# Rounding eight weight tiles per layer on ScalarE instead of VectorE

## The diff under test

A tile that takes the ring place of one of mixer C's query or gate slots (`qC`, `gC`) is now rounded on ScalarE. That is eight tiles per layer, sixteen in all. The tiles behind the other slots with a sigmoid (`fC`, `oA`, `gB` and the mixers' gates) stay on VectorE. The waits and counts follow from `hi_engine`.

```diff
 def hi_engine(c):
 
-    return "dve" if c >= RING and sigmoids(SLOTS[(c - RING) % NSLOT]) else "act"
+    behind = SLOTS[(c - RING) % NSLOT]
+    return "dve" if c >= RING and sigmoids(behind) and behind[1] not in ("qC", "gC") else "act"
```

## The computation

```python
z = x @ w_in                       # column groups: mixers A, B, C, D
# mixer C: q_c, f_c, i_c, g_c (heads of 128 columns)
kc = (1 - lbh) * sigmoid(-f_c);  log_f = log1p(-min(kc, GATE_CLAMP))
hC, S = gla_chunked(silu(q_c), kc, i_c, log_f, S0)
yC = silu(g_c) * head_rms(hC, norm_c)
...
mix = sum_n(gates_n * (y_n @ w_branch[n])) @ w_out
h = layer_norm(ALPHA * x + mix)
x = layer_norm(ALPHA * h + relu(h @ w_up)**2 @ w_down)
```

## Baseline

| what | before |
| --- | --- |
| median of 3 runs | 1564.02 us |
| profiled execution: time, span | 1562.96 us, 1561.1 us |
| TensorE (PE) busy | 1504.1 us (96%) |
| VectorE (DVE) busy | 1017.2 us (65%) |
| ScalarE (ACT) busy | 666.3 us (43%) |
| GpSimd (POOL) busy | 893.4 us (57%) |
| roundings on ScalarE, L640 | 258, mean 1056 ns |
| roundings on VectorE, L869 | 104, mean 731 ns |
| subtractions on GpSimd, L619 | 362, mean 2426 ns |

### Profiler output for the unedited kernel

One profiled execution on the slowest core, in us unless ns is written; L12 is line 12 of the kernel. 1 busy time (PEld: TensorE's weight loads), 2 busy tenths in 40 slices (PEclk: granted clock), 3 DMA queues, 4 the chain that ended last, 5 costly groups with the idle time before them and its releaser, 6 DMA issues.

```text
span 1561.1 us, 26002 instructions
## 1 busy us (share of the span) xinstructions
PE 1504.1 (96%) x10298; PEld 1450.8 (93%) x10298; DVE 1017.2 (65%) x1949; ACT 666.3 (43%) x1222; POOL 893.4 (57%) x387
## 2 busy tenths in 40 slices
PE   7999999999999999999989999999999999999996
PEld 7899998999999999999888998889999999999996
DVE  4975776457776777754449657763578767777444
ACT  5534443443444544433345344444444445444333
POOL 7555444445455666677656554444545565766674
PEclk9999999999999999999989999999999999999999
DMA  7334452544454444444434334444344444444542
GB/s 283 114 118 121 151 179 84 171 143 138 144 170 152 136 136 148 149 152 149 146 96 134 110 121 161 158 131 150 131 142 165 133 151 135 145 143 147 160 149 75
DMA packets 66257, 223.34 MB, mean 143 GB/s; under 512 B 8024, under 2 KB 12632, under 8 KB 66136
## 3 DMA queue, kind: packets, MB, share of 16 engines
q1 hardware_dynamic: 66136, 221.67, 44.0%
HBM read 206.07 MB, written 15.58 MB: 142 GB/s over the span
## 4 chain that ended last, share of the span: by engine, by line
PE 87%; DVE 7%; ACT 2%; issue 2%; DMA 1%; POOL 1%; SPq 0%; DVEq 0%; ACTq 0%
PE gps L1326 25%; PE gps L1328 25%; PE gps L1327 25%; PE xp L1556 2%; PE xp L1558 1%; PE xp L1500 1%; DMA raw<-in_w 1%; PE xp L1548 1%; PE xp L1461 1%; DVE zc L1006 1%; PE xp L1471 1%; POOL wlo L619 1%; PE xp L1450 1%; DVE s L1131 1%; PE gps L1450 1%
## 5 line engine op out<-in xcount | busy, mean ns | idle before, releaser
L619 POOL TENSOR_TENSOR wlo<-raw,whi 128x1024 fp32r<-128x1024 f32 x362 | 877.5, 2426 | 649.0 <-ACT whi L640 397.3
L1326 PE MATMUL gps<-xh,whi 128*128 128x320 f32 (+1 forms) x2000 | 641.0, 320 | 22.2 <-DVE xl L851 8.3
L1327 PE MATMUL gps<-xl,whi 128*128 128x320 f32 (+1 forms) x2000 | 623.8, 312 | 0.0
L1328 PE MATMUL gps<-xh,wlo 128*128 128x320 f32 (+1 forms) x2000 | 623.6, 312 | 0.0
L640 ACT ACTIVATE whi<-raw 128x1024 fp32r<-128x1024 f32 x258 | 272.4, 1056 | 356.0 <-PE gps L1328 298.0
L1326 PEld LDWEIGHTS gps<-xh,whi 128*128 128x128 f32 x2000 | 379.8, 190 | 30.6 <-issue 14.3
L1327 PEld LDWEIGHTS gps<-xl,whi 128*128 128x128 f32 x2000 | 381.2, 191 | 3.3 <-issue 0.2
L1328 PEld LDWEIGHTS gps<-xh,wlo 128*128 128x128 f32 x2000 | 380.8, 190 | 0.0
L1326 PE MATMUL gps<-ah,whi 128*128 128x320 f32 x640 | 199.1, 311 | 0.6
L1327 PE MATMUL gps<-al,whi 128*128 128x320 f32 x640 | 197.8, 309 | 0.0
L1328 PE MATMUL gps<-ah,wlo 128*128 128x320 f32 x640 | 197.7, 309 | 0.0
(11 more groups left out here) (307 smaller groups left out, 1861.7 us busy)
## 6 DMA issues: line engine op xcount, KB each, us to landing
raw<-in_w SPq DMA_DIRECT2D x362, 512.0 KB, 3.5
s<-in_st SPq DMA_DIRECT2D x24, 512.0 KB, 4.5
out_ss<-s SPq DMA_DIRECT2D x24, 512.0 KB, 2.7
con<-in_cst SPq DMA_DIRECT2D x4, 462.0 KB, 5.2
out_sp<-pst SPq DMA_DIRECT2D x24, 64.0 KB, 2.6
mix<-in_x SPq DMA_DIRECT2D x4, 320.0 KB, 5.1
out_y<-mix SPq DMA_DIRECT2D x8, 160.0 KB, 1.9
ee<-in_cst SPq DMA_DIRECT2D x1, 224.0 KB, 3.9
```

The costliest lines, as they stand in the source:

```text
L619: nc.gpsimd.tensor_tensor(wlo[:, c % RING, :, :], raw[:, c % RING, :, :], whi[:, c % RING, :, :].bitcast(F32), ALU.subtract).then_inc(lo_d ...
L1326: M(out, hi, xhi, start=start, stop=False)
L1327: M(out, hi, xlo, start=False, stop=False)
L1328: return M(out, lo, xhi, start=False, stop=stop)
```

## Forecast, written ahead of the run

TensorE, 96% busy, was taken as the bound, so only its waits, here 9.2 us over both layers, could be won. Gains of 3.9 and 2 us, nearly 6 together, gave 1558 us, range 1553 to 1564.5.

## Measured

New time over old: 0.9972, so close to no change.

The kernel after takes 1559.43 us (median of 20 runs, 1555.27 to 1563.6) against 1563.8 us before (20 runs); the ratio is 0.9972 with a 95% interval of 0.9963 to 0.998, which is 3.1 to 5.8 us less. The profiled execution took 1556.09 us with a span of 1554.3 us.

The account below looks back on a forecast made before the run.

Parts of the forecast that it names:

- TensorE was held up by VectorE in the gate slots of the third mixer: Gate slots, third mixer: they would run at TensorE's pace, and its 3.9 us wait before the mixer's matmuls would almost wholly go.
- ScalarE's round still fits into a slot: Third mixer: eight more casts per layer of 1.06 us make ScalarE's round roughly 3.4 us, within TensorE's 3.54 us slot.
- Of the 5.3 us I count on about 2: Behind the query slots' two scans: about 2 of TensorE's 5.3 us of waits for VectorE's last eviction step would go.
- subtractions pushed onto the scans: Strongest way to a slower kernel: ScalarE's copy delays GpSimd's subtraction onto the scans, four more 2.4 us stalls, about 1570 us.
- 3.9 + 2 = 5.9 us: Total gain claimed over both layers: 3.9 us before the mixer's matmuls plus 2 us in the query slots, nearly 6.

## Afterwards

### Why the prediction was right in its outcome, and where a step of it failed

The prediction was 1558 us, faster, with 1553 to 1564.5 us; the kernel takes 1559.43 us. Right: TensorE was held up by VectorE in the gate slots of the third mixer, and there the wait goes as expected. Wrong: the gain expected in the mixer's query slots is a loss, so that a total near the forecast is in part luck.

- **The main cause.** Before, VectorE rounded the tile and so released GpSimd's subtraction (2.40 us) 0.24 us ahead of its own product, which then took 2.52 us; its round of 4.24 us was longer than a slot (3.54 us), and TensorE waited 3.9 us ahead of the mixer's first matmuls. With ScalarE rounding, the subtraction starts 2.01 us ahead of the product, the product takes 0.74 us, and that wait is gone. The runs show it: with the four tiles behind the gate slots alone moved to ScalarE the kernel took 1556.09 us (ratio 0.9947); with the casts left on VectorE and only put behind the products, which then met less of the subtraction (0.49 to 1.83 us), it took 1558.08 us (0.9967). Both the meeting with the subtraction and the cast's own time make up the 4.24 us: with the casts moved but the subtraction held back until it met the products again, VectorE's round was 4.05 us and the kernel took 1558.75 us.
- **"ScalarE's round still fits into a slot": right.** The estimate was roughly 3.4 us. One rounding follows another after 3.54 us on ScalarE, TensorE's pace, or after 3.38 us where ScalarE is behind, and no wait for ScalarE appeared in the gate slots.
- **"Of the 5.3 us I count on about 2": wrong.** This term, the waits for a bank behind the scans of the query slots, was to shrink by 2 us and grew by 0.4 us to 5.7 us, and another wait, for the banks ahead of them, which the prediction left out, grew from 0.4 to 2.1 us. The prediction feared subtractions pushed onto the scans; they lay there before, and the scans even became shorter (6.20 us instead of 7.12 in the first layer, 3.42 instead of 6.10 in the second). What became longer stood beside them: a set-up copy of the first layer, 2.50 us instead of 0.39, and the two steps behind the scans of the second, 2.85 and 3.02 us instead of 0.82 each. With only the four tiles behind the query slots moved the kernel took 1561.82 us, ratio 0.9993 (0.9981 to 1.0004), and the same 5.7 and 2.1 us of waits. The query half of the change gains nothing that the runs can tell, and beside the gate half it costs: the four gate tiles alone are 2.4 us faster than the whole change at the same granted clock (0.991, 3 runs each).
- **The sum.** In place of 3.9 + 2 = 5.9 us, TensorE's waits fall by 3.9 and rise by 0.4 and 1.7: 1.8 us net by the rows, 3.0 us by the starts of the mixer's later steps in the two traces, 3.1 us between runs of the same granted clock at the two levels with the most runs (5.2 and 4.4 us at two levels of 2 or 3 runs each). The medians differ by 4.4 us, near the forecast; up to 1.3 us of that is the clock's, whose median is 0.990 in 27 runs of before and 0.991 in the 20 after. The times gain more than the waits in the rows, and where that part lies is open.

The meeting of GpSimd and VectorE fits the Trainium skill, page "SBUF — State Buffer", section "SBUF: two separate sides": the two engines share a port pair that one of them holds for a whole instruction while the other stands still, for VectorE's instructions in a two-port mode, or with two inputs in SBUF beside a GpSimd instruction that reads SBUF. The trace agrees in both directions: a product with both inputs in SBUF took 2.52 us beside a subtraction of 2.40 us, a subtraction that came just behind a VectorE step took 3.04 us, and L886, which reads one input from PSUM, took 0.48 us at 858.55 in the trace before while GpSimd was busy from 853.30 to 860.83.

### What to carry to other kernels

Where a rounding on one engine releases a long GpSimd instruction, the choice of the engine also sets when that instruction begins; look at which VectorE instructions with two SBUF inputs then start just behind it, not only at the time of the rounding. The same move can help in one stage and hurt in the next, so it is worth timing stage by stage: here half of the change gave more (0.9947) than the whole (0.9972). A cheaper cure than another engine may be the order on the same one: the casts behind the products gave 0.9967 with no work moved.

### What was not expected of the hardware

The granted clock differs between executions of the same program at places that the change does not touch. Windows of 10 us (PE, PEld, DVE, ACT, POOL busy, granted clock, DMA share, GB/s), before:

```profile
220.00:230.00 10.00, 8.80 (x53) 8.39 (x52) 3.78 (x11) 4.18 (x11) 5.11 (x3) 0.83 0.76 261
...
260.00:270.00 10.00, 8.93 (x51) 7.47 (x50) 5.13 (x15) 4.23 (x8) 5.93 (x3) 0.86 0.17 54
...
360.00:370.00 10.00, 10.00 (x56) 9.49 (x56) 6.71 (x20) 4.06 (x9) 2.95 (x2) 0.86 0.50 173
```

and after:

```profile
990.00:1000.00 10.00, 9.85 (x60) 9.70 (x61) 4.49 (x11) 2.97 (x7) 4.76 (x2) 0.83 0.60 225
```

The profile before has three such stretches in the first layer's later mixers that the profile after lacks, and the latter has one in the second layer that the former lacks. Within the one near 360 us matmuls of the dense product start every 0.27 us instead of every 0.15, TensorE's level of 1.2 GHz instead of 2.4 (granted clock 0.50 from 360.50 to 362.50); TensorE had just waited 1.3 us in a mixer's stage, as it does in the trace after at the same place, where the clock stays up. Across 264 to 279 us the two traces move apart by 1.6 us, and across 343 to 382 us by another 1.6 us (4.66 to 6.24 us). The mean clock of one execution of the kernel before lies between 0.988 and 0.994, and with it its time between 1568.97 and 1559.5 us. So two single executions can't tell a change of 3 us. Many runs of the same granted clock, or the length of the stage in the trace, come closer, though for the four gate tiles alone the two still differ: 6.7 to 7.6 us at equal clock, 4.4 us in the trace. Why the clock falls in one execution and not in another at the same place stays open.
